# A mixture-of-experts stage whose experts add their results to the output rows themselves

### Which function is being tuned?

```python
h2 = rms_norm(x, norm2_g)
# hier_moe(h2):
g_idx = argmax(gl);  p_g = softmax(gl)[g_idx]          # one of 4 groups
top_v, top_i = lax.top_k(el_sel, 2)                     # two of its 8 experts
w = softmax(top_v) * p_g                                # two weights a token
# for each of the 32 experts, on its tokens:
ys = (silu(xb @ w_gate[eid]) * (xb @ w_up[eid])) @ w_down[eid]     # FF width 512
out = zeros.at[row_tok].add(ys * row_w)
x = x + out
```

### What does the change do?

The output tensor itself now holds the running sum. SyncE stores x2 into it ahead of the expert stage. A second table, w_rows, has the weight of each row of each expert, and ScalarE multiplies by it as it copies y. GpSimd fetches the present output rows of the expert's tokens (cur, two buffers), adds them to y and scatters the sum back; the next fetch is issued when that scatter has landed, since two experts can share a token. y_rows and the last pass are gone. The weights have ten slots, the two new ones where x2 was. The path for experts with more than 128 tokens is changed in the same way.

```diff
-N_SLOTS = 8
+N_SLOTS = 10
+        cur = sb("cur", [P, 2, 1024], F32, at=cur_at)
...
 @@ SyncE
             for i in range(4):
                 store_h2(i)
+                store_x2(i)      # sp.dma_start(out_v[:, i, :], x2[:, i, :]) -> x2_stored
...
             for q in range(4, 6 * N_EXP):
+                if q == 8:
+                    sp.wait_ge(S["x2_stored"], N_TILES * DMA)
                 load_piece(q)
...
-            for i in range(N_TILES):
-                if i >= 4:
-                    sp.wait_ge(S["res_done"], 2 * i - 6)
-                for c in range(2):
-                    sp.dma_start(comb[:, i % 4, c, :], y_v[:, c, i, :]).then_inc(S[f"comb_in{i % 4}"], DMA)
 @@ TensorE, once, behind the routing
+            pe.wait_ge(S["tables_done"], 1)
+            pe.wait_ge(S["route_step"], R_WEIGHTS)
+            for t in range(N_TILES):
+                for c in range(2):
+                    last = pe.matmul(bank(3)[:, 0:32], pick(t, c).bitcast(F32), oh[:, t, c, :],
+                                     start=(t == 0 and c == 0), stop=(t == 7 and c == 1))
 @@ ScalarE, rows_out(e)
                 if e:
                     act.wait_ge(S["scattered"], DMA * e)
+                else:
+                    act.wait_ge(S["rows_weighed"], 1)
-                act.activation(y[:], SC[:, 1, :], ACT.Copy).then_inc(S["y_out"], 1)
+                act.activation(y[:], SC[:, 1, :], ACT.Copy, scale=w_rows[:, e:e + 1]).then_inc(S["y_out"], 1)
 @@ GpSimd
+            def gather_cur(e):
+                pool.indirect_dma_start(out=cur[:, e % 2, :], out_offset=None, in_=out_rows,
+                                        in_offset=bass.IndirectOffsetOnAxis(ap=ids_rows[:, e:e + 1], axis=0),
+                                        bounds_check=1023, oob_is_err=False).then_inc(S["cur_landed"], DMA)
+
+            def add_rows(e):
+                pool.wait_ge(S["y_out"], e + 1 + FREE)
+                pool.wait_ge(S["cur_landed"], DMA * (e + 1))
+                pool.tensor_tensor(y[:], y[:], cur[:, e % 2, :], ALU.add).then_inc(S["y_summed"], 1)
+
             def scatter_rows(e):
-                pool.indirect_dma_start(out=y_dram, ...ids_scatter[:, e:e + 1]...
+                pool.wait_ge(S["y_summed"], e + 1)
+                pool.indirect_dma_start(out=out_rows, ...ids_rows[:, e:e + 1]...
...
+            pool.wait_ge(S["x2_stored"], N_TILES * DMA)
+            pool.wait_ge(S["rows_weighed"], 1)
+            gather_cur(0)
...
             for e in range(N_EXP):
                 if e + 3 < N_EXP:
                     pool.wait_ge(S["xeT_done"], e + 3)
                     gather_rows(e + 3)
-                pool.wait_ge(S["y_out"], e + 1 + FREE)
+                add_rows(e)
                 scatter_rows(e)
+                pool.wait_ge(S["scattered"], DMA * (e + 1))
+                if e + 1 < N_EXP:
+                    gather_cur(e + 1)
 @@ VectorE
+            dve.wait_ge(S["rows_mm"], 10)
+            dve.tensor_copy(w_rows[:, 0:32], bank(3)[:, 0:32]).then_inc(S["rows_weighed"], 1)
...
-                dve.scalar_tensor_tensor(res[:, b, :], comb[:, b, 0, :], wsel[:, 0, i:i + 1], x2[:, i, :], ALU.mult, ALU.add
...
-                dve.scalar_tensor_tensor(res[:, b, :], comb[:, b, 1, :], wsel[:, 1, i:i + 1], res[:, b, :], ALU.mult, ALU.add
```

More of the change, by code:

```diff
@@ L32 @@
 DMA = 16
-R_DIFFS = 91
-NO_ROW = 2048
-N_SLOTS = 8
+R_DIFFS, R_WEIGHTS = 90, 99
+NO_ROW = 1024
+N_SLOTS = 10
 def use_of(e, c):
@@ L58 @@
     ("freq", 72), ("ret_q", 4), ("ret_k", 4), ("ret_g", 4), ("ret_ginv", 4), ("minus_half", 16), ("half_pi", 1),
-    ("strict", 128), ("ones", 128), ("iota", 256), ("token_m", 16), ("rev_grp", 4),
+    ("strict", 128), ("ones", 128), ("iota", 256), ("token_m", 8), ("rev_grp", 4),
 ]
@@ L87, in constants @@
     c["ret_ginv"] = np.tile(gamma ** -P, (P, 1))
-    c["token_m"] = p[:, None] + 128.0 * np.arange(16)[None, :] - NO_ROW
+    c["token_m"] = p[:, None] + 128.0 * np.arange(8)[None, :] - NO_ROW
     c["minus_half"] = np.full((P, 16), -0.5)
@@ L253, in region @@
             return take
-        rt = region(oTH_at, oTH_end)
+        rt = region(oTH_at, oTH_end - 8 * KIB)
         consts_late.append(rt("consts_late", [P, N_CONST - LATE]))
-        count_masks = rt("count_masks", [P, 256], F32R)
+        cur_at = oTH_end - 8 * KIB
         ssq = rt("ssq", [P, 2, 8])
@@ L260, in decoder_layer @@
         rstd2 = rt("rstd2", [P, 8])
-        logits = rt("logits", [P, N_TILES, 36])
         gmax = rt("gmax", [P, 8])
@@ L269, in decoder_layer, with pick @@
         eidx = rt("eidx", [P, 8, 2])
[L270 to L273, removed]
         posm = rt("posm", [P, 2, 32])
         pos = rt("pos", [P, 8, 2])
[L276 to L279, removed]
+        wsel = rt("wsel", [P, 8, 2])
+        cur_ids = rt("cur_ids", [P, 1], I32)
+        cur_w = rt("cur_w", [P, 1])
+        rdead = region(cur_at, oTH_end)
+        logits = rdead("logits", [P, N_TILES, 36])
+        count_masks = rdead("count_masks", [P, 256], F32R)
+        oh = rdead("oh", [P, 8, 2, 32])
+        mask = rdead("mask", [P, 8, 32], F32R)
+        before = rdead("before", [P, 9, 32], F32R)
+        pick_lo = rt("pick_lo", [P, 2, 2, 128], F32R)
+        keyid1 = rt("keyid1", [P, 8, 2, 32], F32R)
+        pick_hi = sb("pick_hi", [P, 6, 2, 128], F32R, at=R_A + 18 * KIB)
+        cur = sb("cur", [P, 2, 1024], F32, at=cur_at)
+        def pick(t, c):
+            return pick_lo[:, t, c, :] if t < 2 else pick_hi[:, t - 2, c, :]
         rs = region(R_WORK + 16 * KIB, R_WORK + 20 * KIB)
-        ids_scatter = rs("ids_scatter", [P, 256], I32)
-        ids_gather = rs("ids_gather", [P, 256], I32)
+        ids_rows = rs("ids_rows", [P, 256], I32)
+        w_rows = rs("w_rows", [P, 256])
         counts_f = rs("counts_f", [P, 33])
@@ L302, in decoder_layer @@
         keyid = [ro(f"keyid{i}", [P, 256], F32R) for i in range(2)]
-        slot_at = [R_HT, R_HT + 16 * KIB, R_WORK, R_B, R_B + 16 * KIB, R_OT, R_OT + 16 * KIB, merged_at[1]]
+        key_w = [ro(f"key_w{i}", [P, 256]) for i in range(2)]
+        slot_at = [R_HT, R_HT + 16 * KIB, R_WORK, R_B, R_B + 16 * KIB, R_OT, R_OT + 16 * KIB, merged_at[1],
+                   R_HT + 32 * KIB, R_HT + 48 * KIB]
         w_in6 = [sb(f"w_slot{i}", [P, 2048], F32, at=slot_at[i]) for i in range(N_SLOTS)]
@@ L316, in decoder_layer @@
         y = sb("y", [P, 1024], F32, at=R_A + 20 * KIB)
-        comb = sb("comb", [P, 4, 2, 1024], F32, at=R_OT)
-        res = sb("res", [P, 4, 1024], F32, at=R_B)
         PROJ = [psum("proj0", [P, 512]), psum("proj1", [P, 512])]
@@ L325, in decoder_layer @@
         h2_dram = nc.dram_tensor("h2_rows", (1024, 1024), F32, kind="Internal").ap()
-        y_dram = nc.dram_tensor("y_rows", (2048, 1024), F32, kind="Internal").ap()
+        out_rows = T["out"][0]
         w_in_v = T["w_in"][0].rearrange("(k p) c -> p k c", p=P)
@@ L334, in decoder_layer @@
         h2_v = h2_dram.rearrange("(i p) d -> p i d", p=P)
-        y_v = y_dram.rearrange("(c i p) d -> p c i d", c=2, p=P)
         wg_v = T["w_gate"][0].rearrange("e (p k) f -> e p (k f)", p=P)
@@ L344, in bank @@
             return [PROJ[0], PROJ[1], TB, OB][n - 4][:, :]
-        names = """pos_in late_in g1_in rows_stored consts_in small_in x_in0 x_in1 x_in2 x_in3 x_sq_done x_ms_done x_rstd_done
+        names = """pos_in late_in g1_in consts_in small_in x_in0 x_in1 x_in2 x_in3 x_sq_done x_ms_done x_rstd_done
             xn_done xT_done hH_done hL_done lam_step ang_step trig_done
@@ L356, in decoder_layer @@
             route_step place_step before_done pos_mm rows_mm
-            weight_exps x0_T x0_H x0_L tables_done w_land0 w_land1 w_land2 w_land3 w_land4 w_land5 w_land6 w_land7 w_used
+            weight_exps x0_T x0_H x0_L tables_done w_land0 w_land1 w_land2 w_land3 w_land4 w_land5 w_land6 w_land7 w_land8 w_land9 w_used
             w_split w_lows idx_copied xe_landed xeT_done xeH_done xeL_done silu_done hid_done hidT_done
-            hidH_done hidL_done y_out scattered comb_in0 comb_in1 comb_in2 comb_in3 res_done out_stored0 out_stored1 out_stored2 out_stored3 head_consts xe_zero v_w v_hi v_lo""".split()
+            hidH_done hidL_done y_out scattered x2_stored cur_landed rows_weighed y_summed head_consts xe_zero v_w v_hi v_lo""".split()
         S = {n: sem(n) for n in names}
@@ L508, in store_h2, with store_x2 @@
                 sp.dma_start(h2_v[:, i, :], h2[:, i % 2, :]).then_inc(S[f"h2_stored{i % 2}"], DMA)
+            def store_x2(i):
+                sp.dma_start(out_v[:, i, :], x2[:, i, :]).then_inc(S["x2_stored"], DMA)
             for i in range(4):
                 store_h2(i)
+                store_x2(i)
             load_piece(2)
@@ L517, in _ @@
             store_h2(N_TILES - 1)
+            store_x2(N_TILES - 1)
             sp.wait_ge(S["xe_landed"], DMA)
             for q in range(4, 6 * N_EXP):
+                if q == 8:
+                    sp.wait_ge(S["x2_stored"], N_TILES * DMA)
                 load_piece(q)
@@ L531, in _ @@
```

(108 more changed lines are left out.)

### What did one profiled run look like?

One profiled execution on the slowest core, in us unless ns is written; L12 is line 12 of the kernel. 1 busy time (PEld: TensorE's weight loads), 2 busy tenths in 40 slices (PEclk: granted clock), 3 DMA queues, 4 the chain that ended last, 5 costly groups with the idle time before them and its releaser, 6 DMA issues.

```text
span 1520.2 us, 19135 instructions
## 1 busy us (share of the span) xinstructions
PE 1421.9 (94%) x7264; PEld 1198.1 (79%) x7265; DVE 990.1 (65%) x1409; ACT 789.6 (52%) x1123; POOL 349.3 (23%) x459
## 2 busy tenths in 40 slices
PE   3899999999999999999999969999999999999980
PEld 3888888888888788888888857888888888888860
DVE  4664664674674533434332868888888888888855
ACT  5553353353354322323232437777777777777740
POOL 6334424424433400000001421111211121121110
PEclk9899999999999999999999979999999999999995
DMA  5210210210210233463341259999999999999938
GB/s 164 60 42 1 59 42 1 60 42 1 60 43 1 70 97 84 109 159 84 83 187 56 98 191 375 376 378 388 381 391 378 390 392 383 383 384 381 386 152 331
DMA packets 133196, 290.54 MB, mean 191 GB/s; under 512 B 17008, under 2 KB 95984, under 8 KB 108528
## 3 DMA queue, kind: packets, MB, share of 16 engines
q1 hardware_dynamic: 122736, 268.31, 49.2%
q0 software_dynamic: 9216, 16.80, 2.9%
q10 hardware_dynamic: 1152, 4.19, 0.7%
HBM read 280.87 MB, written 25.17 MB: 201 GB/s over the span
## 4 chain that ended last, share of the span: by engine, by line
PE 88%; DVE 3%; DMA 2%; POOL 2%; issue 1%; ACT 1%; SPq 0%; POOLq 0%; DVEq 0%; ACTq 0%
PE proj L99 17%; PE proj L101 17%; PE proj L100 17%; PE scores L99 7%; PE scores L101 7%; PE scores L100 7%; PE scores L666 2%; PE outs L730 2%; PE scores L547 2%; DMA comb<-y_rows 2%; PE turned L99 1%; PE turned L101 1%; PE turned L100 1%; PE turned L547 1%; PE turned L703 1%
## 5 line engine op out<-in xcount | busy, mean ns | idle before, releaser
L1640 DVE TENSOR_TENSOR w_low<-w_slot,w_high 128x2048 fp32r<-128x2048 f32 x192 | 428.5, 2285 | 20.1 <-ACT w_high L1111 20.0
L1111 ACT ACTIVATE w_high<-w_slot 128x2048 fp32r<-128x2048 f32 x190 | 349.5, 1910 | 2.6 <-DMA w_slot<-in_w_gate 2.6
L99 PE MATMUL proj<-w_high,xeH 128*128 128x512 f32 x512 | 203.5, 397 | 1.8 <-DVE xeL L1708 1.2
L101 PE MATMUL proj<-w_high,xeL 128*128 128x512 f32 x512 | 200.7, 392 | 0.0
L100 PE MATMUL proj<-w_low,xeH 128*128 128x512 f32 x512 | 200.0, 391 | 0.0
L936 ACT ACTIVATE wCH<-wC_in 128x1024 fp32r<-128x1024 f32 x48 | 47.6, 1052 | 154.7 <-DMA wC_in<-in_w_branch_b 154.7
L1324 POOL DMA_INDIRECT y_rows<-y,ids_scatter x32 | 71.6, 2237 | 220.6 <-ACT y L1139 213.9
L1364 DVE TENSOR_TENSOR wCL<-wC_in,wCH 128x1024 fp32r<-128x1024 f32 x48 | 56.9, 1237 | 93.0 <-ACT wCH L936 93.0
L99 PEld LDWEIGHTS proj<-w_high,xeH 128*128 128x128 f32 x512 | 97.0, 189 | 21.7 <-issue 2.4
L101 PEld LDWEIGHTS proj<-w_high,xeL 128*128 128x128 f32 x512 | 96.5, 188 | 20.9
L100 PEld LDWEIGHTS proj<-w_low,xeH 128*128 128x128 f32 x512 | 96.8, 189 | 19.4
(11 more groups left out here) (273 smaller groups left out, 3129.9 us busy)
## 6 DMA issues: line engine op xcount, KB each, us to landing
w_slot<-in_w_gate SPq DMA_DIRECT2D x64, 1024.0 KB, 7.8
w_slot<-in_w_up SPq DMA_DIRECT2D x64, 1024.0 KB, 7.7
w_slot<-in_w_down SPq DMA_DIRECT2D x64, 1024.0 KB, 7.9
wC_in<-in_w_in SPq DMA_DIRECT2D x32, 512.0 KB, 4.9
wB_in<-in_w_in SPq DMA_DIRECT2D x16, 512.0 KB, 5.9
comb<-y_rows SPq DMA_DIRECT2D x16, 512.0 KB, 10.3
wA_in<-in_w_in SPq DMA_DIRECT2D x12, 512.0 KB, 6.3
x_all<-in_x SPq DMA_DIRECT2D x4, 1024.0 KB, 8.2
```

The costliest lines, as they stand in the source:

```text
L99: pe.matmul(out, lh, rh, start=start, stop=False)
L101: return pe.matmul(out, ll, rh, start=False, stop=stop)
L1111: act.activation(w_high[slot][:], w_in6[slot][:], ACT.Copy).then_inc(S["w_split"], 1)
L1640: dve.tensor_tensor(w_low[slot][:], w_in6[slot][:], w_high[slot][:].bitcast(F32), ALU.subtract).then_inc(S["w_lows"], 1)
```

### How fast was the old version?

| | |
|---|---|
| median of three runs | 1523.95 us (1521.49 to 1524.41) |
| the profiled execution | 1522.0 us, span 1520.2 us |
| TensorE (PE) busy | 1421.9 us, 94% |
| VectorE (DVE) busy | 990.1 us, 65% |
| ScalarE (ACT) busy | 789.6 us, 52% |
| GpSimd (POOL) busy | 349.3 us, 23% |
| DMA | 290.54 MB |
| the chain that ended last | PE 88%, DVE 3%, DMA 2%, POOL 2% |

### Faster or slower?

Change in run time: +3.8%.

| | before | changed |
|---|---|---|
| median of four runs | 1522.87 us | 1580.74 us (1575.35 to 1586.89) |
| ratio to before | | 1.0381, interval 1.0341 to 1.0421 |
| profiled execution, span | 1522.0, 1520.2 us | 1575.35, 1573.5 us |
| PE, DVE, ACT, POOL busy | 1421.9, 990.1, 789.6, 349.3 us | 1451.3, 1007.2, 793.7, 525.3 us |
| bytes by DMA | 290.54 MB | 290.56 MB |

The change made the kernel 3.8% slower. The bytes are the same, for the fetches of output rows and the store of x2 took the place of what the last pass read and stored. The profiled execution of the changed kernel is the fastest of its four, about 5 us under their median.

A forecast was written before the change was run, and what follows sets the result against it. TensorE bounds the expert stage before, with DMA engines as full; afterwards GpSimd and its transfers set the pace. 71 us more in the stage less 33 in the tail is 38 at most, taken as 34: 1558 us, range 1508 to 1605.

The forecast's parts named there:

- A ring of GpSimd and its transfers sets the pace: Expert stage: addition, scatter and fetch in series take 20.0 us per expert against 17.77 for matmuls, 71 us in all.
- The terms of the turn: Expert stage, one turn: addition 2.6 us, scatter landing 10.1, gather landing 8.3; 21.0 us, estimated 20.0 once TensorE stalls.
- the idle landing: Expert stage: landings shorten as the DMA engines are less full; an idle one was 4.7 us.
- Two more slots don't shorten the ring: Expert stage: two more slots for weights leave the turn of addition, scatter and fetch as long as it was.
- The tail: End of the kernel: about 33 of 42 us, combining rows, go; an addition and a scatter of 4.7 us are left.
- A little recovered at both ends: Both ends: a little is recovered, so the loss is taken as 34 us instead of 38 at most.
- The other side, 1491 us: Expert stage: landings of 7 us each fit the turn into 17.77 us, fetches fit below 424 GB/s; faster 0.17.

### Why was the prediction right, and where it was not?

**The main cause.** Each expert's fetch of the present output rows waits until the scatter of the expert before has landed, the addition waits for the fetch, and the next scatter for the addition. This ring takes 20.25 us per expert, where the matmuls take 17.77. With as many fetches, additions and scatters, but the fetch taking rows of the stored h2 and so freed from the scatter, the kernel took 1516.5 us instead of 1580.7: the ring costs about 63 us (4.1%), and the last pass that it replaced is worth only 26 us (1495.9 us with neither fetch nor addition, against 1522.5 us before).

**A ring of GpSimd and its transfers sets the pace: right.** The prediction put one turn at 21.0 us under full load and 20.0 once TensorE stalls, +71 us for the stage. From the first to the last y it was +71.9 us. From 1000 to 1440 us GpSimd waited 142.9 us for its scatters and 83.1 us for its fetches, once each per expert. Taking one link out of the ring, the addition, gave about 35 us back (1544.4 us), with the same bytes. That the sum came within 1 us is in part luck: a turn beside weight loads took 20.25 us and not 20.0, and the last four turns, from 1500.59 to 1561.10, took 15.1 us on the mean.

**The terms of the turn: two sizes off that cancel.** The addition was priced at 2.6 us, twice a 512-column one; it took 3.8 us in the stage (median of 1000 to 1440) and 2.33 once VectorE was idle. Two steps between links were not counted: 0.83 us from the addition to the scatter and about 0.8 us from a landing to the next fetch. Against that, landings shortened more than thought: scatter and fetch 7.2 and 8.0 us instead of the 10.1 and 8.3 read before the change. For the idle landing the prediction read 4.7 us, which holds 0.71 us of issue ahead of the DMA; the DMA alone took 3.98. The landing of the scatter went back to 9.9 us when the addition was left out and the ring ran faster. The mean load is not all of it: in the changed kernel with eight slots it was 8.9 us at 343 GB/s.

**Two more slots don't shorten the ring: right.** With eight slots for weights the changed kernel took 1581.1 us, with ten 1580.7.

**The tail: the step that failed.** The prediction took 33 us off the end and left 9. The 33 us are the chain of the last pass before the change, of which these are the first piece, the first read and the last sum (start us, us, what; the last ends at 1517.09):

```profile
1484.10 0.33 SPq L538
...
1487.74 11.51 DMA comb<-y_rows
...
1515.81 1.28 DVE res L1762
```

From the last y to the end of the span it was 43.0 us before and 20.5 after, a gain of 22.5. What stays behind the last y is one more pass of the ring, in series: the chain that ended last in the changed kernel (start us, us, what) shows it.

```profile
1553.72 4.08 DMA cur<-out,ids_rows
1557.80 0.02 issue
1557.84 0.10 issue
1557.94 2.34 POOL y L1332
1560.28 0.02 issue
1560.31 0.03 POOLq L1336
1560.33 0.77 issue
1561.10 1.00 POOL out L1336
```

The scatter starts 8.1 us after the last y, and 12.4 us more pass to the end of the span. The prediction counted no fetch there and only 4.7 us for the last scatter. With neither fetch nor addition the scatter started 1.9 us after the last y and 10.2 us ahead of the end (1480.8 to 1491.0), 12.1 us in all. So the last turn of the ring costs 8.4 of the 20.5 us. The last scatter itself landed after 3.2 us; what fills the 9.2 us from there to the end of the span stays open, for no instruction stands there.

**"A little recovered at both ends": wrong.** 4 us were taken off the loss for it. The beginning was 3.9 us later instead: the first y started at 941.5 instead of 937.6 us. The prediction put the stores of x2 and the small matmuls for the rows' weights ahead of the stage, at about 1 us. TensorE runs these matmuls for 7.0 us before it turns the first rows, as the changed kernel's chain shows:

```profile
896.33 7.01 PE scores L875 x32
```

It turned them at 903.3 instead of 900.1 us, and GpSimd's second fetch of xe, which waits for that turn, started at 905.88 instead of 902.86 us. The tail's 10.5 us, these 4 and 3.9, and 0.9 of the stage make the 19.3 us between the forecast of +34 and the span's +53.3; the profiled execution is also 5 us under the median.

**The other side, 1491 us, had a false condition.** The prediction's other way was that short landings fit the ring into 17.77 us and that the 8 MB of fetches fit below 424 GB/s. In the changed kernel the landings came to 7.2 and 8.0 us, and the turn still didn't fit. With the fetches freed from the scatters the DMA engines gave 386 GB/s, weights landed 22 us after their issue, and the kernel took 1516.5 us. So without the ring the change would have gained 0.3%, not 2%. Of the 21 us lost to this load, the fetches are about 14 and the additions about 7 by the ratios, 17 and 4 by the times.

**What the waits name is not what sets the pace.** TensorE's waits in the changed kernel name the fetch of xe. With that fetch issued one expert earlier these waits vanished and the kernel took 1611.9 us, 31 more. Its scatters landed in 8.6 us instead of 7.2; why is open.

### What carries over to other kernels?

Before a pass at the end is folded into a loop as fetch, add and scatter, add up the one turn that the ordering makes serial, with landings measured under the loop's own load (here 15.2 us of 20.25), and compare it with the loop's period, not with the idle time of the engine that does it. Here a stage in which TensorE was busy and the DMA share was 1.00 had no room for more bytes either, although a short burst had shown a higher rate. When the waits of the busiest engine name a transfer, look at what delays its issue and whether a ring stands behind it: here, feeding the engine earlier only moved the wait.

### What did the runs show of the hardware?

**GpSimd's addition and VectorE's subtractions shut each other out.** VectorE's timeline of the changed kernel, three subtractions each (start us, us):

```profile
1205.70 6.70 DVE L1669 TENSOR_TENSOR w_low<-w_slot,w_high 128x2048 fp32r<-128x2048 f32 x3 [0.57 <-ACT w_high L1127]
...
1212.95 8.91 DVE L1669 TENSOR_TENSOR w_low<-w_slot,w_high 128x2048 fp32r<-128x2048 f32 x3
```

The addition at 1213.27 ran for 4.24 us within the second group. VectorE lost 2.21 us, near the 2.33 us of an addition beside an idle VectorE, and GpSimd's addition took 1.91 us above those 2.33. Over the kernel the mean subtraction went from 2285 to 2466 ns, and stayed at 2287 ns where the additions were left out; the pages, before and then changed:

```profile
L1640 DVE TENSOR_TENSOR w_low<-w_slot,w_high 128x2048 fp32r<-128x2048 f32 x192 | 428.5, 2285 | 20.1 <-ACT w_high L1111 20.0
L1669 DVE TENSOR_TENSOR w_low<-w_slot,w_high 128x2048 fp32r<-128x2048 f32 x192 | 463.2, 2466 | 22.6 <-ACT w_high L1127 22.5
```

The Trainium skill, "SBUF — State Buffer", section "SBUF: two separate sides", says that VectorE's instructions with two SBUF inputs and GpSimd's share a port pair as an exclusive lock for the whole instruction. The trace agrees: a subtraction of 2.28 us from 1212.95 ends at 1215.23, and an addition of 2.33 us behind it ends at 1217.56, where the trace has 1217.51; VectorE's loss of 2.21 us is about one addition.

**The same DMA engines gave 421 to 424 GB/s and 385 to 386 GB/s when full**: the first in the burst of weight loads from 904 to 916 us of the kernel before (share 1.01 and 1.02), the second in the stage with rows fetched and scattered beside them (share 1.00). What in the mix lowers it was not tried.

**A scatter of about 64 rows landed in 3.2 us at the end of the changed kernel and in up to 10.2 us beside weight loads**, so a serial transfer is priced from landings of its own loop. The loop's mean rate alone doesn't give that price: the median scatter landed in 7.2 us at 348 GB/s, in 8.9 at 343 (eight slots), in 8.6 at 329 (xe fetched earlier) and in 9.9 at 366 (no addition).
